# First expert quad's rows picked by a one-hot product on TensorE instead of a gather through memory; routing tables moved behind the first gate and up

### Which function is being tuned?

```python
def hier_moe(x, w_group, w_router, w_gate, w_up, w_down):
    ...
    g_sel = jnp.argmax(group_p, axis=-1)
    ...
    top_v, top_i = lax.top_k(e_logits, MOE_TOP_K)          # 2 experts of 32 for each token
    gates = jax.nn.softmax(top_v, axis=-1) * g_prob
    expert = g_sel[:, None] * MOE_EXPERTS_PER_GROUP + top_i
    ...
    def expert_rows(args):
        xb, e = args
        hid = jax.nn.silu(xb @ w_gate[e]) * (xb @ w_up[e])  # 1024 -> 512
        return hid @ w_down[e]                              # 512 -> 1024
    ...
    y = jnp.zeros_like(xt).at[tok].add(y_as)                # sum of gate * expert output
```

### What does the change do?

For the first quad of each layer the rows are no longer gathered. VectorE makes a matrix `picked` (tokens x 128 slots, one or zero) from the positions of each token's two assignments, as soon as the ranks are there and ahead of the rest of the routing, and TensorE multiplies it with the normalized rows (six products of 128x128 with 128x512). ScalarE copies the result to `xg`, once the stores of those rows are done, since `xg` lies on the first tile of rows. The normalized rows are made by ScalarE, no longer by VectorE, before its exponentials. The tables are built by TensorE behind gate and up of the first expert and read by VectorE behind its first `gated`; gathers serve quads 1 to 7. The eviction of the transposed rows is cut in two halves with a signal each. Five filler products of 128x512 are put ahead of the rank sums and four behind them. The positions in the working tensors are laid out anew, and the tables' results lie in banks 6 and 7.

```diff
@@ gpsimd
-                pool.wait_ge(S["xnT_ps"], 6 * (2 * l + 2))
-                nc.gpsimd.memset(xg, 0.0).then_inc(S["xg_zero"], 1)
-                pool.wait_ge(S["xg_zero"], l + 1)
                 pool.wait_ge(S["route_done"], 2 * l + 1)
...
-                for c in range(QUADS):
-                    if c:
-                        pool.wait_ge(S["xg_T"], l * QUADS + c)
+                for c in range(1, QUADS):
+                    pool.wait_ge(S["xg_T"], l * QUADS + c)
                     gather(c, S["xgathered"])
@@ scalar, moe_act
                 squares(l)
+                act.wait_ge(S["sq_done"], l + 1)
+                for i in range(TILES):
+                    nc.scalar.activation(xn[0:LEN[i], i, :], h[0:LEN[i], i, :], ACT.Copy,
+                                         scale=rstd[0:LEN[i], 2 * l + 1, i:i + 1]).then_inc(S["xn_ready"], 1)
...
-                act.wait_ge(S["route_done"], 2 * l + 2)
+                act.wait_ge(S["xn_stored"], 16 * TILES * (l + 1))
+                for g in range(2):
+                    act.wait_ge(S["rt_tab"], 4 * l + 1 + g)
+                    nc.scalar.activation(xg[:, 512 * g:512 * g + 512], ps[:, 6 + g, :], ACT.Copy
+                                         ).then_inc(S["rows_picked"], 1)
@@ vector, route
-                for i in range(TILES):
-                    L = LEN[i]
-                    V.tensor_scalar(xn[0:L, i, :], h[0:L, i, :], rstd[0:L, n, i:i + 1], None, ALU.mult
-                                    ).then_inc(S["xn_ready"], 1)
...
+                v(V.tensor_scalar(over, R2, float(SLOTS) - 0.5, None, ALU.is_gt))
+                v(V.scalar_tensor_tensor(A2, over, 1.0e4, R2, ALU.mult, ALU.add))
+                v(tt(A2, A2, B(nx.unsqueeze(1), 3, 32), ALU.add))
+                v(tt(OD, O2, B(A2.unsqueeze(2), 3, 2, 32), ALU.mult))
+                v(V.tensor_reduce(pos.rearrange("p (a b) -> p a b", a=3), OD, AX_X, ALU.add))
+                for i in range(TILES):
+                    o_ = V.tensor_scalar(picked[:, i, :], iota, pos[:, 2 * i:2 * i + 1], None, ALU.is_equal)
+                v(o_)
+                for i in range(TILES):
+                    o_ = V.scalar_tensor_tensor(picked[:, i, :], iota, pos[:, 2 * i + 1:2 * i + 2], picked[:, i, :],
+                                                ALU.is_equal, ALU.add)
+                o_.then_inc(S["rt_OH"], 1)
                 v(V.tensor_scalar(nx, cnt, float(SLOTS - 1), None, ALU.add))
...
@@ vector, xT_evac
-                    tt(buf, bank(0, KD, P, n=2), bc(nw.unsqueeze(2), KD, P), ALU.mult).then_inc(N["xT_ready"], 1)
+                    for k0 in (0, KD // 2):
+                        half = slice(k0, k0 + KD // 2)
+                        tt(buf[:, half], bank(0, KD, P, n=2)[:, half], bc(nw[:, half].unsqueeze(2), KD // 2, P), ALU.mult
+                           ).then_inc(N["xT_ready"], 1)
@@ vector, moe_dve
                 xT_evac(S, l * QUADS, xT[0])
-                overflow(l)
                 for c in range(QUADS):
...
                         gated(S, QUAD * n4 + q)
+                        if q == 0 and c == 0:
+                            read_tables(l)
+                            overflow(l)
+                            place_tables()
@@ tensor, moe_pe
+            def stay_busy_5(n):
+
+                for _ in range(n):
+                    MM(ps[:, 5, :], ones, con[:, C_MASK:C_MASK + 512], start=True, stop=True)
+
             def moe_pe(l):
+                stay_busy_5(5)
                 pe.wait_ge(S["rt_A"], l + 1)
...
                 m_.then_inc(S["rt_R"], 1)
+                stay_busy_5(4)
...
+                def select():
+
+                    pe.wait_ge(S["rt_OH"], 3 * l + 1)
+                    pe.wait_ge(S["xn_ready"], (2 * l + 2) * TILES)
+                    for g in range(2):
+                        for i in range(TILES):
+                            m_ = MM(ps[:, 6 + g, :], picked[0:LEN[i], i, :], xn[0:LEN[i], i, 512 * g:512 * g + 512],
+                                    start=(i == 0), stop=(i == TILES - 1))
+                        m_.then_inc(S["rt_tab"], 1)
...
-                pe.wait_ge(S["xgathered"], 16 * (l * QUADS + 1))
+                select()
+                pe.wait_ge(S["rows_picked"], 2 * (l + 1))
                 turn(S)
-                pe.wait_ge(S["route_done"], 2 * l + 2)
...
                         gate_up(S, s, n, xT[c % 2], q, half_free=(b == 0))
+                        if b == 0:
+                            tables()
...
                         if q == 1 and c + 1 < QUADS:
-                            pe.wait_ge(S["xgathered"], 16 * (n4 + 2))
+                            pe.wait_ge(S["xgathered"], 16 * (l * (QUADS - 1) + c + 1))
                             turn(S)
```

More of the change, by code:

```diff
@@ L276, in in_uT @@
             return flat if len(dims) == 1 else flat.rearrange("p (a b) -> p a b", a=dims[0])
-        in_uT(TOK)
-        OPm, OBm, OBg = in_uT(6, SLOTS), in_uT(6, COLS), in_uT(6, COLS)
+        OBm, OBg = in_uT(6, COLS), in_uT(6, COLS)
+        after_tables = ucur[0]
         ucur = [0]
-        tokens = in_uT(TOK)
+        tokens, weight = in_uT(TOK), in_uT(TOK)
+        ucur = [max(after_tables, ucur[0])]
+        X_AT = ucur[0]
         xT0 = in_uT(KD, P)
@@ L284, in build @@
         hidT = in_uT(P)
-        SQUARES_AT = TOK + D_MODEL // QUAD
+        SQUARES_AT = X_AT + D_MODEL // QUAD
         assert ucur[0] >= SQUARES_AT + D_MODEL
         sq_out = uT_flat[:, SQUARES_AT:SQUARES_AT + D_MODEL]
-        weight = in_uT(TOK)
+        OPm = in_uT(6, SLOTS)
+        picked = cvt_all[:, 0:TILES * P].rearrange("p (a b) -> p a b", a=TILES)
         xg = xn[:, 0, :]
@@ L357, in build @@
                      "hg_e hg_qk hg_att hg_acc hg_in hg_x hg_y hg_ex hg_upd hg_tr hg_out lg_ps rt_diff rt_exp "
-                     "rt_A rt_R rt_OH rt_tab route_done xn_stored xg_zero xgathered weight_ready "
+                     "rt_A rt_R rt_OH rt_tab route_done xn_stored rows_picked xgathered weight_ready "
                      "xg_T xT_ready wgu0 wgu1 wgu2 wd0 wd1 wd2 gu_ps sg_ready hid_ready gu_half "
@@ L1422, in route @@
                 v(tt(gates[:, :, 1:2], gates[:, :, 0:1], rt_e2, ALU.mult))
+                v(V.tensor_scalar(nx, iota[:, 0:32], float(SLOTS), None, ALU.mult))
                 dve.wait_ge(S["rt_R"], l + 1)
@@ L1434, in route @@
                 v(tt(exb, incl, nx, ALU.subtract))
-                v(V.tensor_scalar(over, R2, float(SLOTS) - 0.5, None, ALU.is_gt))
                 v(V.tensor_scalar(exb, exb, float(SLOTS), float(SLOTS * (EXPERTS - 1)), ALU.mult, ALU.add))
@@ L1455, in route, with read_tables @@
                 tt(tc(OBg), tc(OBg), B(gates[:, :, :].unsqueeze(3), TILES, 2, COLS), ALU.mult).then_inc(S["rt_OH"], 1)
-                dve.wait_ge(S["rt_tab"], 2 * l + 1)
-                v(V.tensor_scalar(none, ps[:, 2, 0:QCOLS], 0.5, NOWHERE, ALU.is_lt, ALU.mult))
-                v(V.tensor_scalar(slot_token[:, :], ps[:, 2, 0:QCOLS], -1.0, None, ALU.add))
+            def read_tables(l):
+                dve.wait_ge(S["rt_tab"], 4 * l + 3)
+                v(V.tensor_scalar(none, ps[:, 6, 0:QCOLS], 0.5, NOWHERE, ALU.is_lt, ALU.mult))
+                v(V.tensor_scalar(slot_token[:, :], ps[:, 6, 0:QCOLS], -1.0, None, ALU.add))
                 v(tt(rows, slot_token[:, :], none, ALU.add))
                 V.tensor_copy(gidx[:, :], rows).then_inc(S["route_done"], 1)
[L1462 to L1465, removed]
+                dve.wait_ge(S["rt_tab"], 4 * l + 4)
+                v(V.tensor_scalar(last_slot[:, 0:1], ps[:, 7, 16:17], -1.0, None, ALU.add))
+                v(V.tensor_copy(last_slot[:, 1:2], ps[:, 7, 17:18]))
+                V.tensor_copy(slot_gate[:, :], ps[:, 7, 0:QCOLS]).then_inc(S["route_done"], 1)
                 dve.wait_ge(S["route_done"], 2 * l + 2)
@@ L1481, in moe_dve, with place_tables @@
                 nw = vec[:, V_NORM + KD * (2 * l + 1):V_NORM + KD * (2 * l + 2)]
-                for r in range(TILES):
-                    v(V.tensor_scalar(tokens[:, AT[r]:AT[r] + LEN[r]], iota[:, 0:LEN[r]], float(AT[r]), None, ALU.add))
-                v(V.tensor_scalar(last_weight[:, :], tokens, last_slot[:, 0:1], last_slot[:, 1:2], ALU.is_equal, ALU.mult))
+                def place_tables():
+                    for r in range(TILES):
+                        v(V.tensor_scalar(tokens[:, AT[r]:AT[r] + LEN[r]], iota[:, 0:LEN[r]], float(AT[r]), None, ALU.add))
+                    v(V.tensor_scalar(last_weight[:, :], tokens, last_slot[:, 0:1], last_slot[:, 1:2], ALU.is_equal,
+                                      ALU.mult))
                 def weigh(N, c):
@@ new lines, in tables @@
+                def tables():
+                    for table, O in enumerate((OBm, OBg)):
+                        pe.wait_ge(S["rt_OH"], 3 * l + table + 2)
+                        for k in range(6):
+                            L = LEN[k // 2]
+                            for q in range(QUAD):
```

(18 more changed lines are left out.)

### Where does the old version spend its time?

How to read it: one execution, slowest core, us unless ns; L and a number is a source line. 1 busy time by engine, 2 the same in 40 slices (tenths; PEclk the granted TensorE clock), 3 DMA queues, 4 the chain that set the end, 5 groups by cost and what they waited for, 6 DMA issues and landing times.

```text
span 1689.0 us, 27128 instructions
## 1 busy us (share of the span) xinstructions
PE 1225.0 (73%) x12214; PEld 794.5 (47%) x12214; DVE 459.0 (27%) x862; ACT 361.1 (21%) x754; POOL 67.0 (4%) x66
## 2 busy tenths in 40 slices
PE   7999986899575665565665989979485565664764
PEld 6777766764442322232232777874342322332322
DVE  4556434441511101100112257511611100110112
ACT  2344112141121111111112132623121111111112
POOL 0000003400000000000000011000000000000000
PEclk9999986699688877887888999978587887787888
DMA  6243000057689999999999221035799999999996
GB/s 263 100 149 113 2 26 15 3 175 279 255 351 419 419 422 421 419 420 421 421 421 393 103 101 50 1 125 193 303 387 420 417 420 423 420 420 419 421 421 254
DMA packets 73294, 473.25 MB, mean 280 GB/s; under 512 B 5712, under 2 KB 15312, under 8 KB 53840
## 3 DMA queue, kind: packets, MB, share of 16 engines
q1 hardware_dynamic: 70864, 466.68, 67.9%
q0 software_dynamic: 2304, 4.72, 0.8%
HBM read 468.28 MB, written 6.77 MB: 281 GB/s over the span
## 4 chain that ended last, share of the span: by engine, by line
PE 50%; DMA 30%; issue 8%; DVE 5%; SPq 5%; ACT 2%; DVEq 0%; POOLq 0%; ACTq 0%
DMA arena<-in_wu 27%; PE ps L1681 17%; PE ps L2160 11%; PE ps L2095 5%; SPq L454 4%; PE ps L2177 3%; DVE arena L1013 2%; DMA arena<-in_wd 2%; PE ps L2291 2%; DVE uT L1013 1%; PE ps L1860 1%; DMA arena<-in_wA 1%; PE ps L2030 1%; PE ps L1718 1%; PE ps L2104 1%
## 5 line engine op out<-in xcount | busy, mean ns | idle before, releaser
L1681 PE MATMUL ps<-uT,arena 128*128 128x288 f32 x1216 | 306.0, 412 | 1.8 <-DMA arena<-in_wA 1.5
L2160 PE MATMUL ps<-arena,xn 128*32 128x256 f32 x2048 | 160.5, 482 | 149.3 <-DMA arena<-in_wu 112.7
L1681 PEld LDWEIGHTS ps<-uT,arena 128*128 128x128 f32 x1216 | 232.1, 193 | 67.0 <-issue 2.2
L2160 PE MATMUL ps<-arena,uT 128*32 128x256 f32 x2048 | 161.1, 483 | 125.8 <-DMA arena<-in_wu 89.1
L1013 DVE TENSOR_TENSOR uT<-uT,ps 128x128 f32<-128x128 f32 (+1 forms) x72 | 21.4, 302 | 718.8 <-ACT uT L908 646.6
L2160 PEld LDWEIGHTS ps<-arena,xn 128*32 128x32 f32 x2048 | 80.0, 138 | 232.4 <-DMA arena<-in_wu 126.8
L2160 PEld LDWEIGHTS ps<-arena,uT 128*32 128x32 f32 x2048 | 83.2, 138 | 204.9 <-DMA arena<-in_wu 99.8
L2177 PE MATMUL ps<-arena,uT 128*32 128x256 f32 x2048 | 125.5, 385 | 21.1 <-issue 14.4
L921 ACT ACTIVATE xn<-ps 32x256 f32<-32x256 f32 x248 | 92.8, 374 | 197.0 <-PE ps L2177 102.4
L908 ACT ACTIVATE uT<-ps 128x128 f32<-128x128 f32 x64 | 17.8, 277 | 497.4 <-PE ps L2160 497.3
L1013 DVE TENSOR_TENSOR h<-h,ps 128x1024 f32<-128x1024 f32 (+3 forms) x82 | 75.4, 930 | 145.7 <-PE ps L2186 80.0
(11 more groups left out here) (365 smaller groups left out, 1149.2 us busy)
## 6 DMA issues: line engine op xcount, KB each, us to landing
arena<-in_wd SPq DMA_DIRECT2D x64, 2048.0 KB, 34.7
arena<-in_wg SPq DMA_DIRECT2D x62, 2048.0 KB, 32.2
arena<-in_wu SPq DMA_DIRECT2D x62, 2048.0 KB, 31.0
arena<-in_wA SPq DMA_DIRECT2D x11, 2048.0 KB, 8.2
arena<-in_wC SPq DMA_DIRECT2D x8, 2048.0 KB, 8.1
arena<-in_w_out_ab SPq DMA_DIRECT2D x3, 2048.0 KB, 8.4
arena<-in_wg SPq DMA_DIRECT2D x4, 1024.0 KB, 6.7
arena<-in_wu SPq DMA_DIRECT2D x4, 1024.0 KB, 9.4
```

Of the source, the lines that this page charges most:

```text
L1681: m_ = MM(ps[:, banks[t % len(banks)], 0:TOK], ring[s][:, k, (t % 4) * P:(t % 4 + 1) * P], uT[:, k, :], start=(k == 0), stop=(k == KD - 1))
L2160: m_ = MM(out, x[:, k, SLOTS * q:SLOTS * (q + 1)], wgub[s][:, :, k, P * g:P * (g + 1)], start=(k == 0), stop=(k == KD - 1))
```

### How fast was the old version?

| what | value |
| --- | --- |
| median of 3 runs | 1690.11 us (1686.08 to 1691.36) |
| the profiled execution, its own time | 1690.93 us |
| its span in the profile | 1689.0 us |
| TensorE busy, share of the span | 1225.0 us, 73% |
| VectorE busy, share | 459.0 us, 27% |
| ScalarE busy, share | 361.1 us, 21% |
| mean granted TensorE clock | 0.855 of full speed |
| bytes moved by DMA, mean rate | 473.25 MB, 280 GB/s |

### What was predicted before the run?

The prediction took weight loads to bound the experts from the fourth on. Gains of 8.5 - 1.2 plus 7 - 1.2 made about 13 us, 14 us with a warmer clock: 1676 us, range 1669 to 1683 us.

### Faster or slower?

Change in run time: -0.42%.

The changed kernel took 1680.97 us (median of 11 runs, 1671.96 to 1685.00), the kernel before 1686.69 us (11 runs, 1683.22 to 1691.36): a ratio of 0.9958 with a 95% interval of 0.9938 to 0.9978, so 0.42% faster. In a second session, where it ran again unaltered, the ratio was 0.9959 (0.9942 to 0.9977). Executions of one kernel differ by more than the change is worth (the changed kernel's by 13 us), so the lengths of the stages, read from the traces, say more than the medians. The marks are the first copy of the logits by VectorE (`LG<-ps`), the first half load (`arena<-in_wg` with 1 MB), the first norm product behind layer 0 and the end of the last down products.

The account below looks back on a forecast made before the run.

Parts of the forecast that it names:

- a warmer clock: Whole kernel: fillers raise a clock that stood at 0.50, lifting the forecast gain from about 13 us to 14 us.
- Loads bound the experts: From the fourth expert on, weight loads bind at 418 GB/s; an earlier first waiting load comes off the end, once per layer.
- Layer 0 wins 7 to 10 us: Layer 0 routing: `picked` ready near 451 us, select 5 to 8 us, load at 461 to 464 us, 7 to 10 us sooner.
- Layer 1 wins 6 to 8 us: Layer 1 routing: stores still land near 1213 us, transposes begin near 1215 instead of 1220.20 us, load 6 to 8 us sooner.
- the sum's 7: Layer 1's gain as entered in the forecast's sum: 7 us, less 1.2 us given back.
- Given back: 1.2 us in each layer: Each layer's gather of the second quad, half a megabyte, falls among weight loads and costs about 1.2 us at 418 GB/s.
- The tables on TensorE delay buffers: Tables built on TensorE delay buffers with several microseconds of queued loads as slack; no cost entered in the sum.

### Why was the prediction right in its direction and too large in its size?

The forecast was 1676 us against 1690.11, about 14 us faster: 8.5 us in layer 0 and 7 us in layer 1, less 1.2 us in each. Measured were 5.7 us between the medians of 11 runs (1680.97 against 1686.69 us, ratio 0.9958, 0.9938 to 0.9978), and 8.0 to 8.5 us by the stage lengths of the traces. The median was inside the stated range of 1669 to 1683 us, but that owes something to luck: the forecast started from 1690.11 us, the median of 3 runs, and over 11 runs the kernel before took 3.4 us less. The same gain of 5.7 us counted from 1690.11 gives 1684.4 us, outside the range. A last microsecond of the forecast, for a warmer clock, rested on no row: norm and mixer of layer 1, between the two mixtures, took 263.85 us in both kernels.

**The main cause of the gain.** The first half load that waits, and every load after it, is issued sooner behind the logits: 24.6 instead of 33.1 us in layer 0 and 29.5 instead of 35.4 us in layer 1. That is 14.4 us won, of which the load-bound stages gave back 5.8 to 6.2. In layer 0 the transposes begin 20.6 us behind the logits copy instead of 26.1, as the rows come from a product (select 5.9 us) and not by tables and a gather that took 4.6 us from the start of its issue; the other 3 us fall between the transposes' start and the half load, where the eviction is cut in halves and the granted clock was 1.00 instead of 0.50. Which of these two gave how much no run shows.

**Loads bound the experts, so a shift of the first load comes off the end.** Right. The stretch between half load and last expert moved 420 GB/s in both kernels.

**Layer 0 wins 7 to 10 us, likeliest 8.5.** Right: 8.5 us. Its parts held too: the matrix was ready 13.0 us behind the logits copy (forecast 13.5), the select took 5.9 us (5 to 8). The fillers earn about 4 of them: without them layer 0's routing took 28.7 us.

**Layer 1 wins 6 to 8 us, since the stores still land late in the queue.** The stores did as forecast: issued right behind the logits copy, they still landed 21.8 us behind it, and with the stores on ScalarE's own queue the wait was gone and routing fell from 29.6 to 26.2 us. The Trainium skill ("DMA: Bandwidth & Descriptors", section "Queues, rings and completion order") says that SP and ACT each have their own rings on the same 16 engines and that descriptors are consumed in ring order; the trace agrees, with 19.4 us to landing behind the weight loads and 10.7 us beside them. The transposes began 5.3 us sooner behind the logits, as forecast (5.2), but the other 1.8 us of the sum's 7 came to 0.6: the gain was 5.9 us. Left out was that TensorE, idle until the stores land, falls to a clock of 0.50: gate and up took 5.35 us instead of layer 0's 3.66. The fillers had run too early for it; without any fillers layer 1's routing was 2.1 us shorter, at 27.5 us.

**Given back: 1.2 us in each layer for the second quad's gather among the loads.** The mechanism was right: with that gather left out, the last expert's gate and up of layer 0 began 1.30 us sooner behind the half load. In layer 1, without fillers and without the dry spell told below, they began 1.4 us later than before the change, 443.2 against 441.8 us. (In layer 0 of that same variant they began at 443.5 us with the gather in place, nearly as early as without it, 443.3 us, for which no reason was found; so layer 0's 1.3 us are less certain.)

**"The tables on TensorE delay buffers that have several microseconds of queued loads as slack."** This is the step that failed: the tables were taken to cost nothing. In total 2.6 us in layer 0 and 3.3 to 3.6 us in layer 1 were given back, 5.8 to 6.2 us where the sum has 2.4. In layer 1 TensorE paused 4.0 us inside the tables and waited for no other engine. The down products then ran at a clock of 0.50, and the load into their buffer was issued 12.7 us behind the half load, whose 4 MB last 10 us at 420 GB/s. DMA fell to 168 GB/s for 2 us, and 20 us moved 381 instead of 422 GB/s: 1.9 us lost. Without fillers, where the pause did not fall into the tables, the stage was 1.9 to 2.2 us shorter, at 420 GB/s. In the six traces with that gather the bytes missing from the 20 us (0.1 to 2.2 us of loading) and the length of the stage rise together but for one, in which 397 GB/s came with 452.02 us. So the slack was real, and a pause that the rows ahead of the forecast did not show used it up (the kernel before has only shorter ones that are seen, up to 1.35 us, in its layer-0 mixer).

The pause of layer 1 is tied to a place in TensorE's instruction stream. It moved 34 products ahead when 33 were put before the tables, and out of the tables into the down products when 18 filler instructions were taken away. Counted in the traces, it stands behind the same number of TensorE's records in all seven traces with this routing (products, weight loads and semaphore events; record 18,318). In the changed kernel the one packet that the instruction queue moved in those 8 us came between 1217 and 1218 us, inside the pause of 1215.7 to 1219.7 us (packets, MB, share of the engines in that microsecond):

```profile
q8 instruction: 1, 0.02, 5.8%
```

The Trainium skill ("Runtime: NRT & Kernel Launch", section "Instruction fetch mechanics") says that a sequencer fetches its instructions by its own DMA queue in blocks of 16 KiB, and that crossing a block is mostly hidden. The traces agree on the size of a packet, and on "mostly": in the changed kernel TensorE idled for 0.5 us or more, waiting for no engine, at 4 of some 97 such places, and this is one of them. The shorter pauses of the layer-0 mixer, in one trace or another, stand behind records 3,009, 4,034, 4,546, 4,801 and 6,338, and one in the second expert behind 8,642, whole multiples of 256 apart within one record.

What TensorE waits for is such a packet. In all 45 pauses of 0.5 us and more at these places, in eight traces, it went on 1.2 to 1.6 us behind the end of a packet of the instruction queue. How soon the packet comes differs between the stages: in the mixer, where DMA moved 4 to 5 GB/s, it started 0.6 to 1.4 us after TensorE was 256 records ahead of the place, and those 256 records took 3.1 to 4.0 us; among the weight loads, at 410 to 428 GB/s, it started 3.1 to 3.8 us after, and they took 5.5 to 6.3 us. Layer 0 of the changed kernel had no pause, though its packet came as late (464.4 us, with DMA as full), because its 256 records held larger work. These stretches (start:end, length, busy PE, PEld, DVE, ACT, POOL, granted clock, DMA share, GB/s):

```profile
461.21:466.85 5.64, 5.18 (x141) 3.56 (x141) 4.08 (x15) 1.19 (x4) 1.19 (x1) 0.75 1.01 420
1213.96:1219.73 5.77, 1.75 (x143) 1.56 (x140) 0.74 (x5) 0.00 (x0) 1.03 (x1) 0.88 1.00 419
```

In layer 1 all 256 records lay in the tables, which keep TensorE busy for 1.75 us; the rest of the 5.77 us was the pause. That it is the traffic that makes the packet late, and not another difference between mixer and experts, is argued from these stretches, as no run took the traffic away.

**What layer 0 gave back beyond the gather.** 1.0 us lies behind the last expert: the first norm product came 8.26 us after the end of the last down products instead of 7.25, with the operations of the other engines in between unchanged. The first tile of its rows was ready 1.4 us ahead of it in the changed kernel and 0.4 us in the kernel before. Here too an instruction packet ends 1.5 to 1.8 us ahead of that product in all eight traces, so TensorE most likely waits for its instructions again, just behind the code of the extra block, which it skips; what places that packet later is not shown. The remaining 0.2 us are within what such marks can tell.

### What carries over to other kernels?

When a stage is bound by a queue of loads, count the slack of each buffer release in us of queued bytes, and set against it not only the work put ahead of the release but also a pause of some us of the engine. Hundreds of tiny products in a row, run while weight loads fill DMA, are a bad place for it: here 256 records of TensorE took at least 5.5 us there, whether they held 1.75 or 5.2 us of work. So look for idle time with nothing waited for, and for a packet of the instruction queue just ahead of its end. Fillers are worth only what follows them without a rest: put them right ahead of the work whose wait ends last. Where executions scatter by as much as a change is worth, cut the traces at marks and compare the stages.

### What did the runs show of the hardware?

- TensorE paused 4.02, 4.34, 3.79, 3.87 and 3.89 us with no other engine to wait for in five traces, each time at the same place of its instruction stream and with one packet of the instruction queue within the pause; 0.66 to 2.96 us were left where such a place fell among larger products. It went on 1.2 to 1.6 us behind the packet's end.
- A packet of the instruction queue started 0.6 to 1.4 us after TensorE was 256 records ahead of such a place with DMA at 4 to 5 GB/s, and 3.1 to 3.8 us after with DMA at 410 to 428 GB/s.
- Three stores of 1.1 MB together, issued on the queue that held the weight loads, took 19 us to land, and 11 us on another engine's queue at the same time, with DMA full in both.
- The granted clock is no sure thing: at the same spacing of select, transposes and gate and up, the latter took 3.66 us in layer 0 of the changed kernel and 5.35 us in the variant without the second gather, which differs only behind it; that alone made its routing 1.5 us longer.
- In the eight traces the code ahead of the first logits copy took from 433.7 to 440.5 us, while every later stage repeated within 0.4 us in two traces of the same kernel. Between 336 and 345 us the clock was 0.50 in one of the longer ones (440.2 us) and 1.00 in the kernel before (437.5 us); what sets it there stays open.
